# First unit of each gated feed-forward: raw residual into the products, the root on the outputs

**Profile.** One profiled execution on the slowest core, in us unless ns is written; L12 is line 12 of the kernel. 1 busy time (PEld: TensorE's weight loads), 2 busy tenths in 40 slices (PEclk: granted clock), 3 DMA queues, 4 the chain that ended last, 5 costly groups with the idle time before them and its releaser, 6 DMA issues. The chain is left out here.

```text
span 3367.2 us, 58483 instructions
## 1 busy us (share of the span) xinstructions
PE 3092.2 (92%) x23801; PEld 2753.6 (82%) x23801; DVE 2439.7 (72%) x3648; ACT 1680.1 (50%) x2444; POOL 142.8 (4%) x164
## 2 busy tenths in 40 slices
PE   7679999899888899999988999999899999988899
PEld 6577777689887789898976899899689898978798
DVE  6669999778765478788577588785668788674555
ACT  4437777654552354544553445544554544442444
POOL 0010000100102000000000000000000000011000
PEclk8879999999899799999986999999899999998899
DMA  9347999767410267586430386784057586300442
GB/s 386 140 175 298 368 372 365 289 246 306 187 69 4 80 255 306 222 312 262 163 127 1 119 312 262 265 308 190 14 229 305 226 310 263 131 5 3 160 182 83
DMA packets 77517, 698.67 MB, mean 207 GB/s; under 512 B 8432, under 2 KB 12528, under 8 KB 55408
## 3 DMA queue, kind: packets, MB, share of 16 engines
q1 hardware_dynamic: 30928, 525.65, 39.8%
q10 hardware_dynamic: 42912, 157.31, 12.3%
q0 software_dynamic: 3456, 12.58, 1.0%
HBM read 691.31 MB, written 4.19 MB: 207 GB/s over the span
## 5 line engine op out<-in xcount | busy, mean ns | idle before, releaser
L1074 PE MATMUL banks<-u_split,w_split 128*128 128x512 f32 x2816 | 1015.2, 404 | 22.8 <-DVE u_split L1319 21.0
L1143 ACT ACTIVATE w_split<-ring 128x1024 fp32r<-128x1024 f32 x513 | 541.2, 1058 | 672.1 <-PE banks L1075 405.9
L1250 DVE TENSOR_TENSOR w_split<-ring,w_split 128x1024 fp32r<-128x1024 f32 x513 | 625.9, 1223 | 293.1 <-ACT w_split L1143 288.4
L1075 PE MATMUL banks<-u_split,w_split 128*128 128x256 f32 x2816 | 797.6, 283 | 0.0
L1074 PEld LDWEIGHTS banks<-u_split,w_split 128*128 128x128 f32 x2816 | 537.5, 191 | 158.5 <-issue 17.8
L1075 PEld LDWEIGHTS banks<-u_split,w_split 128*128 128x128 f32 x2816 | 540.3, 192 | 0.0
L1066 PE MATMUL banks<-h_split,w_split 128*128 128x256 f32 x1408 | 401.4, 285 | 7.9 <-DVE w_split L1250 7.9
L1067 PE MATMUL banks<-h_split,w_split 128*128 128x256 f32 x1408 | 401.3, 285 | 0.0
L1068 PE MATMUL banks<-h_split,w_split 128*128 128x256 f32 x1408 | 401.0, 285 | 0.0
L520 PE MATMUL banks<-bufs_split,ring_split 128*128 128x256 f32 x1376 | 397.6, 289 | 0.0
L584 DVE CUSTOM_DVE_ANT_0 bufs<-bufs 128x1024 f32<-128x1024 f32 x300 | 357.4, 1226 | 12.8 <-DVE w_split L1250 12.7
(11 more groups left out here) (489 smaller groups left out, 4943.0 us busy)
## 6 DMA issues: line engine op xcount, KB each, us to landing
ring<-stream SPq DMA_DIRECT2D x155, 3072.0 KB, 10.9
bufs<-ada ACTq DMA_DIRECT2D x296, 512.0 KB, 10.5
bufs<-ada POOLq DMA_DIRECT2D x23, 512.0 KB, 6.6
bufs<-ada SPq DMA_DIRECT2D x3, 2048.0 KB, 16.0
ring<-stream SPq DMA_DIRECT2D x2, 2688.0 KB, 9.6
bufs<-c_rows SPq DMA_DIRECT2D x9, 512.0 KB, 4.4
ring<-stream SPq DMA_DIRECT2D x1, 2704.0 KB, 13.5
ring<-stream SPq DMA_DIRECT2D x1, 2176.0 KB, 8.9
```

The lines of the kernel that those rows point to most:

```text
L1074: pe.matmul(bank.rearrange("p (a t) -> p a t", a=2), w_high, u_split[:, :, k, :], start=(k == 0), stop=False, skip_group_check=True)
L1075: return pe.matmul(bank[:, 0:SEQ], w_low, u_split[:, 0, k, :], start=False, stop=(k == KC - 1), skip_group_check=True)
L1143: nc.scalar.activation(w_split[:, slot, 0, :], piece(j, b), ACT.Copy).then_inc(high.sem, 1)
L1250: e = nc.vector.tensor_tensor(w_split[:, slot, 1, :], piece(j, b), w_split[:, slot, 0, :].bitcast(F32), ALU.subtract)
```

**Old kernel.**

| what | value |
|---|---|
| measured, median of 3 | 3372.3 us |
| the profiled execution's own time, its span | 3368.99 us, 3367.2 us |
| TensorE busy | 3092.2 us (92%) |
| VectorE busy, ScalarE busy | 2439.7 us (72%), 1680.1 us (50%) |
| granted clock of TensorE, whole span | 0.93 |
| granted clock, last gated stage, 3168 to 3171 us | 0.50 |
| the same, 3171 to 3174 us, 3174 to 3184 us | 0.62, 1.00 |
| idle of TensorE ahead of the first product of the eight gated stages | 21.0 us, 8 times |

**Task.**

```python
def rms_norm(x, g, eps=NORM_EPS):
    xf = x.astype(jnp.float32)
    y = xf * lax.rsqrt(jnp.mean(xf * xf, axis=-1, keepdims=True) + eps)
    return (y * g.astype(jnp.float32)).astype(x.dtype)

def adaln(x, g, shift, scale):
    return rms_norm(x, g) * (1 + scale[:, None, :]) + shift[:, None, :]

def swiglu(h, w_in, w_out):
    a, b = jnp.split(h @ w_in, 2, axis=-1)
    return (jax.nn.silu(a) * b) @ w_out
...
        h = adaln(x, norm_g[i, 0], shift[:, 0], scale[:, 0])
        x = x + MACARON_W * gate[:, 0, None] * swiglu(h, ffn_w_in[i, 0], ffn_w_out[i, 0])
```

**Modification.** In unit 0 of every gated stage the products take x times gain, not divided by the root, as high and low parts in a buffer of their own, with two more columns that hold the shift. The sums come out as 256 raw columns and one column of shift times weight; VectorE multiplies the raw ones by the inverse root, and the shift's column is added as the bias of silu and in the gate's product. Scale, root, reciprocal and spread move from the end of the stage before into the gated stage, with the spread behind the products of chunk 1. The normalized chunks, which the units from 1 on take, are made behind the raw ones, and VectorE takes up the sums of unit 0 behind the last of them. In unit 0 each product is three matmuls of 258 columns in place of one of 512 and one of 256. Two of the four zeroing matmuls move ahead of the first product. Some names are shorthand: RAW is 258, `all_rstd` is the root by token over both column blocks.

```diff
-        self.u_split = split("u_split", 1, [P, 2, KC, SEQ])
+        self.u_split = split("u_split", 1, [P, KC, 2, SEQ])
...
+        self.raw_split = nc.alloc_sbuf_tensor_at("raw_split", [P, 2, KC, RAW], mybir.dt.float32r, offset=bufs_at + 8192 * 6)
...
-    for c in (0, 2, 4, 6, 7):
-        if c < KC - 2:
+    for c in (0, 4, 2, 5, 6, 7):
+        if c < KC // 2:
...
                         last = up_block(b, slot, k)
                     last.then_inc(piece_used.sem, 1)
 
+            def raw_block(b, slot, k):
+
+                return three(core.psum[:, b, 0:RAW], lambda part: w_split[:, slot, part, k * P:(k + 1) * P], lambda part: raw[:, part, k, :],
+                             start=(k == 0), stop=(k == KC - 1))
+
+            def zero(banks):
+                for b in banks:
+                    pe.matmul(core.psum[:, b, :], core.zeros[:, 0:P], core.zeros[:], start=True, stop=True)
+
             def first_up_products():
 
+                zero((6, 7))
                 for b in range(2):
                     pe.wait_ge(low.sem, low.at(b + 1))
                 for k in range(KC):
-                    pe.wait_ge(u_low.sem, u_low.at(k + 1))
+                    pe.wait_ge(raw_low.sem, raw_low.at(k + 2))
                     for b in range(2):
-                        last = up_block(b, b, k)
+                        last = raw_block(b, b, k)
                         if k == KC - 1:
                             last.then_inc(piece_used.sem, 1)
+                    if k == 1:
+                        pe.wait_ge(inverse.sem, inverse.at(1))
+                        for t in range(2):
+                            last = pe.matmul(spread_out[:, t, :], core.by_token[:, 2 + t:3 + t].to_broadcast([P, P]), core.const("ident"),
+                                             start=True, stop=True)
+                        last.then_inc(spread.sem, spread.count(1))
                 for b in range(2, 4):
                     pe.wait_ge(low.sem, low.at(b + 1))
                     for k in range(KC):
-                        last = up_block(b, b % 3, k)
+                        last = raw_block(b, b % 3, k)
                     last.then_inc(piece_used.sem, 1)
+                zero((4, 5))
...
-            for b in range(4):
-                pe.matmul(core.psum[:, 4 + b, :], core.zeros[:, 0:P], core.zeros[:], start=True, stop=True)
             up_products(1, 1)
             down_products(0, 1)
...
-            def silu(j, at):
-
-                act.wait_ge(a_summed.sem, a_summed.at(at))
-                nc.scalar.activation(silu_a[j % 2], silu_a[j % 2], ACT.Silu).then_inc(act_done.sem, 1)
+                    nc.scalar.activation(silu_a[j % 2], silu_a[j % 2], ACT.Silu).then_inc(act_done.sem, 1)
+                    return
+                for f in range(2):
+                    last = act.activation(silu_a[0][:, f, :], silu_a[0][:, f, :], ACT.Silu, bias=raw_shift[:, f:f + 1])
+                last.then_inc(act_done.sem, 1)
...
+            def raw_high_part(c):
+
+                act.activation(raw[:, 0, c, 0:SEQ], core.x[:, c, :], ACT.Copy, scale=core.gain[:, c:c + 1]).then_inc(raw_high.sem, raw_high.count(1))
+
             loaded(0, 0)
             for b in range(early, 2):
                 high_part(0, b, b, b)
-            for c in range(KC):
-                if shift is not None:
-                    apply_shift(core, act, u_split[:, 0, :, :], src, shift, c, u_high)
-                else:
-                    act.activation(u_split[:, 0, c, :], src[:, c, :], ACT.Copy).then_inc(u_high.sem, u_high.count(1))
-                if c == 3 and early < 3:
-                    high_part(0, 2, 2, 2)
+            act.activation(raw[:, 0, :, SEQ:RAW], shift.unsqueeze(2).to_broadcast([P, KC, 2]), ACT.Copy).then_inc(raw_high.sem, raw_high.count(1))
+            raw_high_part(0)
+            act.wait_ge(scaled.sem, scaled.at(1))
+            act.activation(core.by_token[:, 2:4], core.by_token[:, 2:4], ACT.Sqrt).then_inc(rooted.sem, rooted.count(1))
+            for c in range(1, 5):
+                raw_high_part(c)
+            act.wait_ge(spread.sem, spread.at(1))
+            act.activation(rstd.rearrange("p (a t) -> p a t", a=2), spread_out, ACT.Copy).then_inc(rstd_ready.sem, rstd_ready.count(1))
+            for c in range(5, KC):
+                raw_high_part(c)
+            if early < 3:
+                high_part(0, 2, 2, 2)
+            for c in range(2):
+                apply_shift(core, act, u_split[:, :, 0, :], src, shift, c, u_high)
             high_part(0, 3, 3, 0)
-            copy_a(0, 0)
+            for c in range(2, KC):
+                apply_shift(core, act, u_split[:, :, 0, :], src, shift, c, u_high)
             if ranges:
...
+            def first_a():
+
+                dve.wait_ge(piece_used.sem, piece_used.at(2))
+                dve.tensor_copy(raw_shift[:, 0:2], core.psum[:, 0:2, SEQ])
+                dve.tensor_tensor(silu_a[0], core.psum[:, 0:2, 0:SEQ], all_rstd, ALU.mult).then_inc(a_summed.sem, 1)
+
+            def first_product():
+
+                dve.wait_ge(piece_used.sem, piece_used.at(4))
+                dve.tensor_copy(raw_shift[:, 2:4], core.psum[:, 2:4, SEQ])
+                dve.tensor_tensor(b_sum, core.psum[:, 2:4, 0:SEQ], all_rstd, ALU.mult).then_inc(b_summed.sem, 1)
+                dve.wait_ge(b_summed.sem, b_summed.at(1))
+                dve.wait_ge(act_done.sem, act_done.at(1))
+                for f in range(2):
+                    last = dve.scalar_tensor_tensor(h_full[:, f, :], b_sum[:, f, :], raw_shift[:, 2 + f:3 + f], silu_a[0][:, f, :],
+                                                    ALU.add, ALU.mult)
+                last.then_inc(h_ready.sem, 1)
...
+            def raw_low_part(c):
+
+                dve.wait_ge(raw_high.sem, raw_high.at(c + 2))
+                dve.scalar_tensor_tensor(raw[:, 1, c, 0:SEQ], core.x[:, c, :], core.gain[:, c:c + 1], raw[:, 0, c, 0:SEQ].bitcast(F32),
+                                         ALU.mult, ALU.subtract).then_inc(raw_low.sem, raw_low.count(1))
+
+            def normed(c):
+
+                dve.scalar_tensor_tensor(src[:, c, :], core.x[:, c, :], core.gain[:, c:c + 1], rstd, ALU.mult, ALU.mult)\
+                    .then_inc(applied.sem, applied.count(1))
+
+            applied = core.event("norm_applied")
+            dve.tensor_scalar(core.by_token[:, 2:4], core.psum[:, sums_bank:sums_bank + 2, sums_column], 1.0 / D, NORM_EPS, ALU.mult, ALU.add)\
+                .then_inc(scaled.sem, scaled.count(1))
+            for b in range(early, 2):
+                low_part(0, b, b, b)
+            dve.wait_ge(raw_high.sem, raw_high.at(1))
+            dve.tensor_tensor(raw[:, 1, :, SEQ:RAW], shift.unsqueeze(2).to_broadcast([P, KC, 2]), raw[:, 0, :, SEQ:RAW].bitcast(F32), ALU.subtract)\
+                .then_inc(raw_low.sem, raw_low.count(1))
+            raw_low_part(0)
+            dve.wait_ge(rooted.sem, rooted.at(1))
+            dve.reciprocal(core.by_token[:, 2:4], core.by_token[:, 2:4]).then_inc(inverse.sem, inverse.count(1))
+            for c in range(1, KC):
+                raw_low_part(c)
+            if early < 3:
+                low_part(0, 2, 2, 2)
+            dve.wait_ge(rstd_ready.sem, rstd_ready.at(1))
             for c in range(KC):
-                if shift is not None:
-                    apply_root(core, dve, src, core.x, core.gain, c)
-                if c == 1:
-                    for b in range(early, 2):
-                        low_part(0, b, b, b)
-                if c >= 1:
+                normed(c)
+                if c:
                     u_low_part(c - 1)
-                if c == 5 and early < 3:
-                    low_part(0, 2, 2, 2)
+                if c == 2:
+                    low_part(0, 3, 3, 0)
             u_low_part(KC - 1)
-            low_part(0, 3, 3, 0)
-            sum_a(0, 0)
+            first_a()
             if ranges:
...
-    after = NextNorm(core, "root", core.buf(9), 4)
+    after = NextNorm(core, "raw", core.square_row, 4)
...
-              then=None if last else "root", next_key=next_key, ahead=ahead)
+              then=None if last else "raw" if s else "root", next_key=next_key, ahead=ahead)
```

More of the change, by code:

```diff
@@ L46 @@
 HALF = P // 2
+RAW = SEQ + 2
 F32 = mybir.dt.float32
@@ L369, in __init__ @@
                            for q in range(SLOTS)]
-        at = nc.sbuf_base
+        bufs_at = at = nc.sbuf_base
         self.bufs = sb("bufs", [P, 10, 2048])
@@ L395, in __init__ @@
         self.psum = nc.alloc_psum_tensor("banks", [P, 8, 512], F32)
+        self.raw_split = nc.alloc_sbuf_tensor_at("raw_split", [P, 2, KC, RAW], mybir.dt.float32r, offset=bufs_at + 8192 * 6)
+        self.sums_at = None
         self.names = {}
@@ L410, in weight_slots, with square_row @@
         return [self.bufs_split[:, i, 0:D], self.bufs_split[:, i, D:2 * D], self.w_spare[:]]
+    def square_row(self, c):
+        rows = self.state[:].rearrange("p a n -> p (a n)") if c < KC // 2 else self.spare[:]
```

(120 more changed lines are left out.)

**Forecast.** TensorE was taken to set the pace in gated stages, with the chains into the first product and unit 1 deciding. 8 x 3.4 + 5 + 8 gave near 40 us at most, 35 likeliest: 3407 us, range 3386 to 3426.

**Effect.** New time over old: 1.0123, so slower.

The changed kernel takes 3415.16 us, the median of four runs (3411.49 to 3416.53), beside 3371.28 us before, by now the median of four as well (3364.99 to 3378.35). The ratio is 1.0123, with a 95% interval of 1.0108 to 1.0138: 43.9 us slower.

The account below looks back on a forecast made before the run.

Parts of the forecast that it names:

- Where the time is decided: Gated stages: the gain on unit 0 has to pass unit 1, which before the change starts with no wait left.
- The first product: Start of each gated stage: first product 1.5 us behind the sums of squares, about 2.4 us earlier than before.
- The spread between the products: Unit 0 of each gated stage: the spread, now between products, gives back about 1.2 us of the earlier start.
- through with unit 0: End of unit 0: TensorE finishes some 2 us earlier, with two zeroing matmuls gone from that end.
- Three matmuls of 258 columns: Products of unit 0: three of 258 columns should cost what 512 and 256 columns do.
- The chain: Into unit 1: sums at 17 us, unit 1 about 21.3 instead of 17.9, plus 3.4 a stage, 1 more in five.
- TensorE was to idle: Ahead of unit 1 in each gated stage: TensorE idles near 5 us.
- What fills that chain: VectorE ahead of unit 0's sums: 24 chunk passes instead of 16, 3.1 us more, plus waits for spread and fourth weight block.
- VectorE's order: VectorE's extra chunk passes run in order ahead of unit 0's sums, 3.1 us more, so the sums come at 17 us.
- The clock: Behind the idle time ahead of unit 1: the clock's fall costs 1 us a stage, an estimate.
- The step that failed: Final sum over the gated stages: near 40 us at most, 35 likeliest, as some overlap would be better than counted.
- The strongest way to the other side: Unit 0: VectorE's extra passes fit in TensorE's time, 2 us a stage come through, 3356 us; chance of faster 0.07.

**Why the prediction was right, and where its sum fell short.**

The main cause of the slowdown is the order of the work: VectorE and ScalarE make the normalized chunks ahead of the sums, the silu and the weight split that let TensorE into unit 1. TensorE waits 46.0 us in eight waits there, where it had 1.7 us. With the sums, the silu and that split put ahead of chunks 3 to 7 on both engines, and no work left out, the kernel took 3384.3 us in place of 3415.2.

- **Where the time is decided.** The forecast said that unit 1 starts in time only because its chain just keeps up, and that an earlier unit 0 is worth nothing if that chain comes later. This held. The earlier first product gained 16.4 us over the eight stages, and the later start of unit 1 took it back and 30.2 us more. Eight VectorE passes put ahead of the sums in the kernel before, and nothing else, made it 26.1 us slower.
- **The first product** was forecast 2.4 us earlier a stage; it came 16.4 / 8 = 2.05 us earlier. The spread between the products was to give back 1.2 us; it holds them up for 0.7 us in the last stage (3212.48 to 3213.16). TensorE was to be through with unit 0 some 2 us earlier, and two zeroing matmuls have moved away from its end: in the last stage it took 18.0 us from the last sum to the end of the zeroing before and takes 15.8 us now.
- **Three matmuls of 258 columns** were to cost what 512 and 256 columns do. At full clock three of them take 0.36 us (starts 0.12 us apart), the pair before 0.35 us. Close to equal: the difference comes to some 2 us over the 256 products of the eight stages, an estimate from these starts.
- **The chain.** The last chunk was put about 16 us and the sums of unit 0 17 us behind the sums of squares. The last stage shows 16.2 and 16.8 us, and 14.0 us before. Unit 1 was to start 3.4 us later a stage and 1 us more in five of them, 32 us in all; it starts 30.2 us later, 4.3 us in those five stages and 2.9 us in the other three. TensorE was to idle near 5 us there; it waits 5.8 us on average.
- **What fills that chain** was told too simply: eight more passes on VectorE, 3.1 us, and waits that got no size of their own. The passes on the raw chunks take that time, but VectorE also stood for 2.95 us until ScalarE, behind the spread, had made the last raw high parts, so the first normalized chunk starts 7.3 us behind the sums where it started at 2.2 us. Of these 5 us the kernel before had 2.95 us to spare, in which VectorE stood ahead of the fourth weight block; now 0.72 us of that wait are left in the middle of the chunks. So 5.0 - 2.95 + 0.72 = 2.8 us arrive at the sums.
- **VectorE's order was named as what holds the sums, ScalarE's only for the silu of c_row.** In seven of the eight stages ScalarE's queue holds the silu of unit 0 itself: in the second stage the sums end at 1206.97, and the silu starts at 1208.05, behind the last shift, the table load (1.28 us) and the silu of c_row (1.06 us). With the sums alone moved ahead of chunks 3 to 7 on VectorE the kernel got slower, 3427.7 us, as ScalarE's silu stayed behind its last shift. Both queues have to change together.
- **The clock** was forecast at 1 us a stage, an estimate. It falls from 1.00 to 0.50 in the wait, and the stretch behind it grew by 12.3 / 8 = 1.5 us. With the wait filled with zeroing matmuls the clock stayed at 1.00, that stretch lost its extra time (16.8 to 17.0 us in every stage in place of 18.3 to 19.4), and the kernel took 3407.3 us.
- **The step that failed** is the last one: the terms added to 40 us, called the most it could be, and 5 us were taken off because "some overlap will be better than I count". Unit 1 did start 2 us earlier than counted, 30.2 in place of 32.2 us, but the clock's term was 12.3 in place of 8 us. So the eight stretches from the last sum of squares to the end of unit 0's down products hold 42.5 us, and the kernel became 43.9 us slower, against 36 us by the forecast of 3407 us.
- **The strongest way to the other side**, that the extra passes fit into the time of unit 0, is excluded by the wait of 5.63 us at its end.

What stays open: the 13 us that the kernel with the changed order is still above the one before. 7.6 us of it lie in the eight stretches: 16.6 us are gained ahead of the first product, 10.1 us are lost between it and unit 1, and 14.1 us behind the start of unit 1, where waits for later weight blocks have come up. The rest wasn't followed. Nor was it measured what a stage would cost with the better order on both engines and without the eight extra passes.

**What to carry to other kernels.**

When work is moved out of the way of a first product, look at which queue it moves into and what stands behind it there. A chain that only just keeps up with TensorE gives back every microsecond that is put ahead of it, and an earlier start of TensorE turns into a longer wait at that place. If the chain crosses two engines, its links must be moved ahead in both queues; moving one alone can make it worse. A wait of 5 to 6 us is priced with the slower clock behind it, here 1.5 us for each against the kernel before and 1.8 us (14.6 / 8) against the same stretch at full clock.

**What the hardware showed that was not expected.**

- The clock's fall doesn't follow from the length of a wait alone. In the kernel before with its sums put 3.2 us later by eight more VectorE passes, the waits ahead of unit 1 were alike (2.7 to 2.9 us from the last zeroing matmul's start to unit 1 in seven stages), yet the stretch from there to the last down product of unit 0 took 18.4 us in four of the seven and 16.8 to 17.0 us in three. These are its windows behind such a wait in the second gated stage, 2.4 us long, and in the fourth, 2.3 us long:

```profile
1210.00:1212.00 2.00, 1.91 (x11) 1.72 (x12) 1.97 (x3) 0.74 (x3) 0.00 (x0) 1.00 0.00 0
1212.00:1214.00 2.00, 2.00 (x14) 1.75 (x13) 2.00 (x3) 1.75 (x2) 0.00 (x0) 1.00 0.00 0
...
1934.00:1936.00 2.00, 1.77 (x9) 1.63 (x10) 1.97 (x4) 0.74 (x3) 0.00 (x0) 0.92 0.00 0
1936.00:1938.00 2.00, 2.00 (x7) 1.67 (x7) 2.00 (x3) 1.02 (x2) 0.00 (x0) 0.50 0.00 0
```

  The granted clock (the third number from the end) stays at 1.00 in one and drops to 0.50 in the other, after TensorE has started again.
- Matmuls that compute nothing, put into the eight waits ahead of unit 1, made the kernel faster, by 7.8 us between the medians (with runs that overlap) and by 14.6 us in the stretches behind the waits. They kept the clock at 1.00, and unit 1 started no earlier.
- A switch to silu's table costs 1.28 us on ScalarE here: in the last gated stage of the changed kernel the sums end at 3225.03, the load starts at 3225.11, and the silu at 3226.40. The Trainium skill, "ScalarE: Activation LUTs", section "What ACT_TABLE_LOAD costs", gives 1283 ns for the load, which the trace agrees with, and a drain of 1380 ns beside it, which this place doesn't show; the measurement decides.
